# ScalarE's table sets loaded by hand: one set for Exp and Ln, the other loads written ahead of their waits

**Profiler page.** The page is one execution under the profiler, slowest core; times in us unless marked ns, Lnnn a source line. Parts: engine busy times, 40 slices in busy tenths (PEclk is TensorE's granted clock), DMA queues, the critical chain, the costliest instruction groups (busy, mean ns, idle before and its releaser), DMA issues. The chain is left out here.

```text
span 793.0 us, 11161 instructions; the slowest of 8 cores (764.2 to 793.0 us)
## 1 busy us (share of the span) xinstructions
PE 727.1 (92%) x4750; PEld 594.0 (75%) x4750; DVE 453.2 (57%) x623; ACT 338.3 (43%) x392; POOL 83.1 (10%) x123
## 2 busy tenths in 40 slices
PE   8999999999899999999999999999899988259775
PEld 8998788799899889888888888888888765123221
DVE  4585778584668865654444445355637213775444
ACT  4447575424689973354333344523527211010000
POOL 1400015001000000000000000103120001514310
PEclk9999999999999998888888899999899999655555
DMA  8645565423323244447665886578762997499995
GB/s 271 204 167 194 176 212 180 139 73 141 107 91 123 107 160 160 162 157 263 211 199 212 264 253 233 198 264 255 262 209 88 325 334 281 155 329 332 339 345 202
DMA packets 24625, 166.06 MB, mean 209 GB/s; under 512 B 3197, under 2 KB 3749, under 8 KB 5120
## 3 DMA queue, kind: packets, MB, share of 16 engines
q1 hardware_dynamic: 18960, 129.09, 48.3%
q0 software_dynamic: 5600, 36.25, 13.8%
q10 hardware_dynamic: 16, 0.01, 0.0%
HBM read 165.20 MB, written 0.14 MB: 209 GB/s over the span
## 5 line engine op out<-in xcount | busy, mean ns | idle before, releaser
L148 DVE TENSOR_TENSOR wL<-ring,wH 128x2048 fp32r<-128x2048 f32 x86 | 197.1, 2292 | 173.9 <-ACT wH L140 173.5
L140 ACT ACTIVATE wH<-ring 128x2048 fp32r<-128x2048 f32 x85 | 162.6, 1913 | 177.5 <-PE psum L154 157.8
L152 PE MATMUL psum<-wH,inH 128*128 128x512 f32 (+1 forms) x384 | 154.5, 402 | 0.2 <-DVE wL L148 0.2
L154 PE MATMUL psum<-wH,inL 128*128 128x512 f32 (+1 forms) x384 | 152.0, 396 | 0.0
L153 PE MATMUL psum<-wL,inH 128*128 128x512 f32 (+1 forms) x384 | 151.9, 396 | 0.0
L152 PE MATMUL psum<-inH,wH 128*128 128x256 f32 x360 | 106.8, 297 | 3.7 <-DVE wL L148 2.9
L153 PE MATMUL psum<-inL,wH 128*128 128x256 f32 x360 | 105.0, 292 | 0.0
L154 PE MATMUL psum<-inH,wL 128*128 128x256 f32 x360 | 104.9, 291 | 0.0
L152 PEld LDWEIGHTS psum<-wH,inH 128*128 128x128 f32 x384 | 77.8, 203 | 16.8 <-DVE wL L148 2.5
L154 PEld LDWEIGHTS psum<-wH,inL 128*128 128x128 f32 x384 | 77.9, 203 | 14.1
L153 PEld LDWEIGHTS psum<-wL,inH 128*128 128x128 f32 x384 | 77.8, 203 | 13.1
(11 more groups left out here) (497 smaller groups left out, 1055.6 us busy)
## 6 DMA issues: line engine op xcount, KB each, us to landing
ring<-in_w_stream SPq DMA_DIRECT2D x87, 1024.0 KB, 5.2
own_ring<-in_w_own SPq DMA_DIRECT2D x12, 1024.0 KB, 8.9
ring<-in_w_own SPq DMA_DIRECT2D x4, 1024.0 KB, 15.2
own_late_h<-in_w_own SPq DMA_DIRECT2D x4, 1024.0 KB, 18.0
own_beside<-in_w_own SPq DMA_DIRECT2D x3, 1024.0 KB, 7.9
own_late_l<-in_w_own SPq DMA_DIRECT2D x3, 1024.0 KB, 12.2
w<-in_cmp_w POOLq DMA_DIRECT2D x2, 1024.0 KB, 11.4
x<-in_w_own SPq DMA_DIRECT2D x2, 1024.0 KB, 12.7
```

Of the source, the lines that this page charges most:

```text
L140: act.activation(wH[:, slot, :], ring[:, slot, :], ACT.Copy).then_inc(hi_ready, 1)
L148: dve.tensor_tensor(wL[:, slot, :], ring[:, slot, :], wH[:, slot, :].bitcast(F32), ALU.subtract).then_inc(split_ready, 1)
L152: pe.matmul(out_, lhs[0], rhs[0], start=start, stop=False)
L154: return pe.matmul(out_, lhs[1], rhs[0], start=False, stop=stop)
```

**Old kernel.**

- three executions: 775.44, 775.52 and 804.41 us, median 775.52 us
- the profiled execution: its own time is not listed apart from those three
- its span, on its slowest core (core 5): 793.0 us
- spans of cores 0 to 3: 769.6 to 772.7 us, mean granted clock 0.921 to 0.925
- TensorE matmul busy: 727.1 us, 92%
- ScalarE busy: 338.3 us, 43%
- VectorE busy: 453.2 us, 57%
- DMA: 166.06 MB, mean 209 GB/s

**Task.**

```python
def stick_breaking(q, k, v):            # 16 heads of 64, blocks of 128 queries
    ...
        z = jnp.einsum('bhqd,bhkd->bhqk', q[:, :, q0:end], k[:, :, :end]) * scale
        log_keep = jnp.where(mask, jax.nn.log_sigmoid(-z), 0.0)
        log_w = jax.nn.log_sigmoid(z) + lax.cumsum(log_keep, axis=3, reverse=True) - log_keep
        a = jnp.where(mask, jnp.exp(log_w), 0.0)
        outs.append(jnp.einsum('bhqk,bhkd->bhqd', a, v[:, :, :end]))

def hgrn2_mixer(q, f_raw, i, lb):
    f = lb + (1.0 - lb) * jax.nn.sigmoid(f_raw.astype(jnp.float32))
    log_f = jnp.log(f)
    ...     # decays are exp() of differences of the running sum of log_f

# first layer: sigmoid gates on both mixers, then silu(gate) * up
# second layer:
log_a = jax.nn.log_sigmoid((glr @ gate_w2 + gate_b).astype(jnp.float32)) / GLA_TAU
gates = jax.nn.sigmoid(ng)
hidden = jax.nn.gelu(blocks @ w1) @ w2
act = jax.nn.gelu(jnp.einsum('cd,chkd->chk', xc, u)) * gc     # 128 experts of each token
```

**Modification.** A call of `preload_act_table_set` loads the named table set of ScalarE at its place in ScalarE's program. Where such calls are written the compiler places none, so each set that the program needs is named. Stick-breaking and the first half of the second layer's decay use one set that has Exp and Ln; the other loads stand ahead of the wait, or of the slab split, before the first function that needs them.

```diff
--- before.py
+++ after.py
@@ -76,6 +76,8 @@
 OWN_COLS = 256 + ND + SMALL
 EXPERTS = PK * PK
 GATHERED = 11
+EXP_SET, LN_SET, LN_EXP_SET = "exp_and_others", "natural_log", "natural_log_exp_and_others"
+SIGMOID_SET, SILU_SET, GELU_SET = "sigmoid_and_others", "silu_and_others", "gelu_apprx_tanh_and_others"
 
 
 def build(nc, ins, out):
@@ -567,6 +569,7 @@
 
             @block.scalar
             def _(act):
+                act.preload_act_table_set(SIGMOID_SET)
                 for k in range(KD):
                     if k == 0:
                         act.wait_ge(first_landed[0], 16)
@@ -599,12 +602,15 @@
                         act.wait_ge(bank_read, state["banks"] + N_WIN_TURNED)
                         act.activation(fk, fk, ACT.Sigmoid).then_inc(sig_ready, 1)
                     elif step == 1:
+                        act.preload_act_table_set(EXP_SET)
                         act.wait_ge(lb_ready, 1)
                         act.activation(lbw[:, 1:3, :], lbw[:, 1:3, :], ACT.Exp).then_inc(lb_ready, 1)
                     elif step == 3:
+                        act.preload_act_table_set(LN_SET)
                         act.wait_ge(f_ready, 1)
                         act.activation(LG[:, :], fk, ACT.Ln).then_inc(log_ready, 1)
                     elif step == 6:
+                        act.preload_act_table_set(EXP_SET)
                         act.wait_ge(mid_ready, 1)
                         act.activation(dec[:, :, :], dec[:, :, :], ACT.Exp)
                     elif step in (7, 9):
@@ -984,6 +991,7 @@
                     a = of(wa, g)
                     act.activation(a, a, ACT.Exp).then_inc(a_ready, 1)
 
+                act.preload_act_table_set(LN_EXP_SET)
                 logs(0)
                 logs(1)
                 gate_copy(act, S_IDLE, 0)
@@ -1567,6 +1576,7 @@
                     act.wait_ge(hidden_turned, p + 1)
                     act.activation(flat(act_H, p), turn_bank(p), ACT.Copy).then_inc(silu_ready, 1)
 
+                act.preload_act_table_set(SILU_SET)
                 split_hi(act, s_in + 2)
                 for p in range(1, N_PAIRS):
                     split_hi(act, s_in + 2 * p + 1)
@@ -1898,10 +1908,12 @@
                 act.activation(own2T[:, :, :].rearrange("p (q c) r -> p c q r", c=2),
                                psum[:, 7, 0:2 * P].rearrange("p (c q r) -> p c q r", c=2, q=NQ)[:, :, 0:3, :], ACT.Copy)\
                    .then_inc(G_["copied"], 1)
+                act.preload_act_table_set(LN_EXP_SET)
                 act.wait_ge(G_["u_ready"], 1)
                 act_chain.step(act, act.activation(ga_[:, :], gu[:, :], ACT.Abs))
                 act_chain.step(act, act.activation(ga_[:, :], ga_[:, :], ACT.Exp, scale=-1.0))
                 act.activation(ga_[:, :], ga_[:, :], ACT.Ln, bias=1.0).then_inc(G_["l_ready"], 1)
+                act.preload_act_table_set(GELU_SET)
                 act.wait_ge(N_["hid_done"], 1)
                 act.activation(hid_parts, psum[:, 2, 0:2 * P], ACT.Copy).then_inc(N_["hid_ready"], 1)
                 act.wait_ge(rstd_ready, last_norm.root)
```

**Predicted.** TensorE sets the pace: 2.1 us first wait, about 0.5 splits and 0.9 clock make 3.5 us; the second layer adds 0 to 0.5, transfers take off 0.5. Forecast 772.2 us, range 769.0 to 776.0 us.

**Effect.** Change in run time: -0.47%.

The kernel after takes 770.03 us (median of 20 executions), the kernel before 774.34 us (median of 20). The ratio is 0.9953 with a 95% interval from 0.9934 to 0.9971: faster by about 3.6 us, within 2%. The prediction was 772.2 us, 3.3 us under 775.52 us, the median of three that it started from; the median of 20 is 1.2 us lower. Three of the change's executions (777.7 to 779.7 us, each with two cores at a mean granted clock of 0.90) and two of the kernel before's (783.4 and 804.4 us) stand apart from the others of their kernel; without them the means are 769.8 and 774.5 us, 4.7 us apart, while the ratio leaves out the 804.4 us alone.

What follows compares the result with a forecast made beforehand.

Steps and rivals of the forecast that it cites:

- Most of the 20.5 us is off the path: Stick-breaking, 222 to 282 us: ScalarE loses 20.5 us of loads, which mostly fill time it would otherwise wait for TensorE.
- The first wait, 2.1 us: Stick-breaking, 205 to 222 us: first two groups' loads delay the chain Abs to split; TensorE's 2.1 us wait is gained.
- The waits for split slabs, 0.5 of 1.4 us: Stick-breaking: TensorE loses 1.4 us in four waits for split slabs, of which about 0.5 us is gained.
- The clock, 0.9 us: 205 to 222 us: granted clock 0.90 loses 1.7 us; about 0.9 us returns when TensorE no longer stops.
- Loads ahead of waits bring nothing: Loads written ahead of waits gain nothing where the compiler's load already ran before the wait, as with the last Gelu.
- transfers bound by bandwidth: Later transfers: 0.5 us taken off TensorE's gain, as some are bound by bandwidth.
- The second layer, 0 to 0.5 us: Second layer's decay: one load of 1.283 us dropped, mostly covered by slab matmuls, gains 0 to 0.5 us.
- The rival: Later stage: denser slab loads and matmuls halve the granted clock for some 10 us; 5 us lost, 777 us.

**Why the prediction was right, and where its terms were off.**

**The cause of the outcome.** The kernel became 3.6 us faster by the ratio because two kinds of TensorE waits in stick-breaking disappeared: with one table set for Exp and Ln, the loads no longer stand in ScalarE's chain to an operand that TensorE needs next. At the start, loads held up the first group's Abs, Exp and Ln; with the loads of the first two groups put back alone, the stretch from TensorE's first scores to the first eviction of outputs took 17.75 us instead of 15.5, and 19.3 us on cores whose clock then fell. Later, loads held up the split of four slabs; with the loads of groups 3 to 8 put back alone, the rest of stick-breaking took 62.7 us instead of 60.4. With the common set alone and every other load as before, both were as short as in the whole change, 75.8 us together against 80.4 in the kernel before.

**Most of the 20.5 us is off the path: right.** The prediction said that ScalarE sheds 16 loads, 20.5 us, and that little of it counts since TensorE was busy for 58.62 of 60 us. ScalarE's busy time fell by 22.8 us in all, and the kernel by 3.6 us.

**The first wait, 2.1 us: right.** The prediction took TensorE's one stop of 2.1 us in the first group as gained. It was worth 2.3 us: the listed wait is counted from the modelled end of a matmul, and the next one otherwise starts before that end. The prediction laid the stop to the loads of the first two groups. By the order of time in the trace only the two loads of the first group stand ahead of the operand that TensorE waited for; no run puts these two back alone.

**The waits for split slabs, 0.5 of 1.4 us: mis-sized.** This is the term that failed. The prediction took it that about a third of four listed waits would come back, and gave no reason. All four went, and they were worth 2.3 us: matmul by matmul 0.47, 0.48, 0.47 and 0.95 us, where the list has 0.22, 0.23, 0.23 and 0.71. With the loads of groups 3 to 8 put back alone the same four waits came back and cost 2.3 us. ScalarE does its half of a split right behind the Ln of one group and the last Exp of another, each of which had its load; without the loads VectorE's half was done 1.5 us before TensorE took the slab at the first of the four places, where TensorE had waited for it before.

**The clock, 0.9 us: right in kind, its size by luck.** The prediction read a granted clock of 0.90 on one core, 1.7 us of a stretch of 17 us, and took about half of that as gained, with no reason for the half. On four of eight cores of the kernel before, the granted clock is 0.90 of full between 205 and 222 us: for a part of that stretch it was at 1.2 GHz instead of 2.4. On each of them it fell within 0.4 us of the end of TensorE's stop of 2.1 us. Those cores took 1.5 us longer over the first group (19.3 against 17.75 us); the other four lost nothing. In the three kernels with the stop, 14 of 24 cores lost clock there; in the three without it and with all cores undisturbed, 0 of 24. So all of it came back on the cores that had lost some, and the mean happens to be 0.9 us a core. The Trainium skill, "TensorE: Matmul & The Clock Gate", section "What's actually happening", says that the watch on TensorE's activity runs freely beside the kernel, so that the moment of a change varies; by that rule one stop can lower the clock on some cores and not on others, and the traces agree, with 14 of 24.

**Loads ahead of waits bring nothing: right, and one costs.** The prediction gave them nothing, as the compiler's loads ran ahead of the waits already. With those loads alone the ratio was 1.0004 (0.9968 to 1.0040). What the prediction missed is that a load written at the head of a block also runs ahead of work that others wait for. In the output stage it delayed the first slab's split by 1.23 us, and TensorE then waited 0.5 us for that slab; with that one load moved behind the split the wait was gone and the stage was back at 66.7 us. The prediction had taken off 0.5 us for another thing, transfers bound by bandwidth; no run looks for that loss by itself, and the 0.3 us that the sum below leaves open have little room for it. That the two sizes are alike is luck.

**The second layer, 0 to 0.5 us: nothing.** The prediction gave the load dropped in the decay up to 0.5 us. From the memory's squares to the squares of the attention output it is 157.5 us before and 157.6 us after on the best three cores of each.

**The rival came in no size that counts.** The prediction's strongest way to a slower kernel was that denser matmuls would lower the granted clock for some 10 us later on, at a cost of 5 us. On all cores of the change the first layer behind the middle norm's squares took 133.2 to 133.3 us, before 133.05 to 134.6. In the second layer, from 530 to 645 us before and 527 to 640 us after, the mean granted clock is 0.97 on five of eight cores after and on two of six before, and 0.98 to 0.99 on the others; the cores at 0.97 took 158.7 to 160.1 us from the memory's squares to the attention output's, the others 157.5 to 157.6. The mean is 158.4 us after and 158.2 us before, 0.2 us more in one execution of each.

**The sum.** The parts measured at their places are 2.3 + 2.3 + 0.9 - 0.5 = 5.0 us on a mean core. Beside the kernel before on one chip the parts fit the runs that had some of them, in the mean span of a core: common set alone 5.1 us faster (parts: 5.5), loads of the first two groups back 1.6 us faster (1.8), loads of groups 3 to 8 back 2.5 us faster (2.7), other loads ahead alone 0.9 us slower (0.5). The time, that of the slowest core, moved by 3.6 us by the ratio and 4.3 us by the medians. Without the three of the change's executions and the two of the kernel before's that stand apart it moved by 4.7 us, from 774.5 to 769.8 us in the mean, near the 5.0 us of the parts; the 0.3 us that are left no run isolates. So the predicted 3.3 us is nearer to the ratio's 3.6 us than its terms deserve: it was 1.8 us short on the splits, and the ratio fell short of the parts by the executions that it holds. And of the 2.2 us between the predicted 772.2 us and the measured 770.03 us, 1.2 us are the starting median, 775.52 us against 774.34.

**What to carry to other kernels.**

Count a table load by the wait that ends behind it, not by its length: 20.5 us of loads were worth 4.6 us, and 0.9 us of clock. Two loads ahead of the first group's Ln, where no earlier group covers them, cost one wait worth 2.3 us (this by the order of time; the run put five back), as much as the twelve of the steady part together, and more with the clock. A wait of the engine that sets the pace costs more than the list of waits says (four listed at 1.4 us cost 2.3), and a stop can cost clock on top. Loads written ahead gain nothing where the compiler's load already starts right behind the operation before it, and one put at the head of a block ahead of a producer's work costs: put it behind the last operation that someone else waits for.

**What the runs showed of the hardware.**

A switch between two table sets took 1.28 us in all, the load's length, with no drain beside it: Exp to Ln 2.16 us with a load between them, 0.88 us without. Exp and Ln of 128x768 took the same 0.85 us from the common set as from their own. One stop of TensorE of 2.1 us was followed by a fall of the granted clock on 14 of 24 cores, and on none of 24 where the stop was missing; it cost those 14 cores 1.5 us more, two thirds of the stop again.
